# Query norms as row scalars on the scores in an eight-core hybrid decoder step

## The chip, the cores and the metric

The kernel is one inference step of a one-layer decoder trunk. It runs on the 8 cores of one Trainium2 chip. The cores share nothing while they run: each has its own slice of the tokens and its own queue of transfers. The metric is the device time of the slowest core in microseconds (us). Differences of less than about 0.3% (1.6 us here) can't be told from no change.

## The reference, cut to what matters

Each head's query and key vectors are normalised by their own root mean square before the scores are taken. A query's norm is one number for each token and head, and it multiplies the whole row of that query's scores.

```python
def rms_norm(x, gain):
    xf = x.astype(jnp.float32)
    return xf * lax.rsqrt(jnp.mean(xf * xf, axis=-1, keepdims=True) + EPS) * gain.astype(jnp.float32)
...
    q = rms_norm(q.reshape(heads), q_gain[:, None, :]) * (HEAD_DIM ** -0.5)
    k = rms_norm(k.reshape(heads), k_gain[:, None, :])
...
    s = jnp.einsum('brnqhe,brnkhe->brnhqk', qb, kc)
    s = jnp.where(valid[:, None], s, -jnp.inf)
    lse = jax.nn.logsumexp(s, axis=-1)
    p = jnp.exp(s - lse[..., None])
    o = jnp.einsum('brnhqk,brnkhe->brnqhe', p, vc)
```

There are three groups of four heads with windows and dilations (128,1), (512,4) and (2048,16). The three groups' outputs are combined by their softmax denominators, so one softmax over the keys of all three groups gives the combined result. Beside this run a pooling branch, gates, the same step for one sample token per core, and copies of the key and value state.

## The kernel before, in words

Each core has 256 prompt tokens of its own, in two blocks of 128, and one sample token, which stands twice behind them (columns 256 and 257, so 258 columns, `CW`). The work on the matrix engine is a list of 128 jobs (`JOBS`), each one product of 24 matmuls into one of three PSUM banks (`n % 3`); every engine walks the same list and does its own part at each job. The jobs in order: keys and values of group 0, of group 1, `U` (4), keys and values of group 2, `Q` (12, one for each group and head), `ZB` (4), `ZA` (4), then `GA` and `GB` in turn (16), `YA`/`YB` (16) and `Y` (8). `Q0` and `ZB0` are the numbers of the first `Q` and `ZB` job.

Every product needs its weights split in two: ScalarE copies the landed weights rounded (`weights_hi`, L673), and GpSimd (for `Q`, `ZB`, `ZA`) or VectorE subtracts to get the rest (L625, L897). SyncE issues all transfers in the order of the job list, and waits within that order. In the jobs `Q0`+3, +7 and +11 the matrix engine also multiplies the rows of one more modulation matrix (`gate(k)`, L1268), three, three and two pieces of 512 KB that land in `gate_in` (issued at L437).

A query job before the change: ScalarE squares the product out of PSUM into `sq` (L731). TensorE sums the squares over the 128 partitions of a head with a matrix of ones (`query_sum`, L1357), one job later, which gives the sum in every partition, 258 columns wide. ScalarE takes the root into `rsq` (L708), one job after the squares and behind that job's `weights_hi`. VectorE inverts it (`query_inverse`, L951) and multiplies it with the product and the gain into `QT` (`query_norm`, L959 and L961); only then is the product's bank free (`dve_freed`), for the product three jobs later.

The jobs `ZA`, `GA` and `GB` carry the attention as hooks: eight steps `s` of two jobs each, one step for a head and a block of tokens. At the even hook of a step TensorE multiplies the scores of all 1024 keys (640 of group 0, 256 of group 1, 128 of group 2) into two PSUM banks, VectorE subtracts the mask and takes the row's maximum in one instruction (`mask_max`, L1027) and negates the maximum (L1030), and ScalarE takes the exponential (L788). At the odd hook, behind the next product, TensorE transposes the probabilities (`probs_T`, L1409). The mask holds 0 or 1e30.

Where these things stand in job `n` of the list, first on ScalarE and then on VectorE:

```python
                    if n - 1 in QJ:
...
                        nc.scalar.activation(rsq[:, i % 2, :], bank(7)[:, 0:CW], ACT.Sqrt, bias=roots[:, 1:2]).then_inc(q_ms, 1)
...
                    if n - 2 in QJ:
                        query_norm(n - 2)
                    if n - 1 in QJ:
                        query_inverse(n - 1)
```

Of the kernel before, what the change touches and what calls it, by code (L numbers as in the profile page):

```python
# [28 lines left out]
P = 128  # L29
# [122 lines left out]
def build(nc, t):  # L152
    whole = ExitStack()
    with whole:
# [56 lines left out]
        rsq = sb("rsq", [P, 2, CW])  # L211
# [10 lines left out]
        mx, nm, psum_row, rinv = (tiny[:, 2 * i:2 * i + 2] for i in range(4))  # L222
# [28 lines left out]
        q_sq, q_sum, q_ms, q_rs = (sem(n) for n in ("q_sq", "q_sum", "q_ms", "q_rs"))  # L251
# [141 lines left out]
        with nc.Block() as block:  # L393
# [248 lines left out]
            def _(act):  # L642
# [41 lines left out]
                for n in range(len(JOBS)):  # L684
# [17 lines left out]
                    if n - 1 in QJ:  # L702

                        i = QJ[n - 1]
                        act.wait_ge(q_sum, i + 1)
                        if i >= 2:
                            act.wait_ge(dve_freed, freed_count[n - 3])
                        nc.scalar.activation(rsq[:, i % 2, :], bank(7)[:, 0:CW], ACT.Sqrt, bias=roots[:, 1:2]).then_inc(q_ms, 1)  # L708
# [17 lines left out]
                    elif n in QJ:  # L726
                        i = QJ[n]
                        act.wait_ge(proj_done, n + 1)
                        if i >= 2:
                            act.wait_ge(q_sum, i - 1)  # L730
                        nc.scalar.activation(sq[:, i % 2, :], bank(n % 3)[:, 0:CW], ACT.Square).then_inc(q_sq, 1)  # L731
# [85 lines left out]
            def _(dve):  # L817
# [130 lines left out]
                def query_inverse(n):  # L948
                    i = QJ[n]
                    dve.wait_ge(q_ms, i + 1)  # L950
                    nc.vector.reciprocal(rsq[:, i % 2, :], rsq[:, i % 2, :]).then_inc(q_rs, 1)  # L951

                def query_norm(n):

                    i = QJ[n]
                    dve.wait_ge(q_rs, i + 1)
                    g = JOBS[n]["f"] // HEADS
                    src, gain, power = bank(n % 3)[:, 0:CW], vec[:, 40 + g:41 + g], rsq[:, i % 2, :]
                    nc.vector.scalar_tensor_tensor(QT[:, i, OWN:], src[:, OWN:], gain, power[:, OWN:], ALU.mult, ALU.mult)  # L959
                    for b in range(2):  # L960
                        done = nc.vector.scalar_tensor_tensor(QT[:, i, b * P:(b + 1) * P].rearrange("p (j m) -> p j m", m=QUAD), by_residue(src)[:, b], gain,  # L961
                                                              by_residue(power)[:, b], ALU.mult, ALU.mult)
                    done.then_inc(dve_freed, 1)
# [55 lines left out]
                def mask_max(s):  # L1019
# [131 lines left out]
                for n in range(len(JOBS)):  # L1151
# [6 lines left out]
                    if n - 2 in QJ:  # L1158
                        query_norm(n - 2)
                    if n - 1 in QJ:  # L1160
                        query_inverse(n - 1)
# [66 lines left out]
            def _(pe):  # L1228
# [120 lines left out]
                def query_sum(n):  # L1349
# [3 lines left out]
                    if i:  # L1353
                        pe.wait_ge(q_ms, i)
                    else:
                        pe.wait_ge(smix_ready, 1)
                    nc.tensor.matmul(bank(7)[:, 0:CW], ones[:, :], sq[:, i % 2, :], start=True, stop=True).then_inc(q_sum, 1)  # L1357
# [121 lines left out]
                for n in range(len(JOBS)):  # L1479
# [22 lines left out]
                    if JOBS[n]["kind"] == "ZB":  # L1502
                        if JOBS[n]["f"] == 2:
                            pe.wait_ge(dve_freed, freed_count[last_of("Q")])
                            nc.tensor.transpose(bank(5)[0:GROUPS * HEADS, 0:E], QT[:, :, OWN], ident).then_inc(q12_done, 1)
# [139 lines left out]
```

## Time and profile before

| what | us |
|---|---|
| median of 3 runs (lowest to highest) | 538.67 (538.26 to 539.71) |
| the profiled execution | 542.64 |
| span of its slowest core, core 2 | 540.9 |
| spans of the eight cores | 526.8 to 540.9 |

The profile is of one execution. Its span is the time from the first to the last instruction of a core; the execution's own time is 1.74 us longer than the slowest core's span. Busy times overlap between engines, so they are not to be added up; what counts for an instruction is whether something waits for it.

### The profile page before, as it was taken

The numbers are of one execution on the slowest core, as the hardware profiler recorded it, in microseconds if no ns is written. First come the engines' busy times: TensorE is split into PE (matmuls) and PEld (weight loads), VectorE is DVE, ScalarE is ACT, GpSimd is POOL, SyncE is SP. The second block draws the span as 40 slices with busy tenths as digits, with TensorE's granted clock in tenths as the row PEclk, the third lists the DMA queues.
The fourth block names the chain that finished last, engine by engine and source line by source line (L and its number), as shares of the span: only waits on it lengthen the run. The fifth ranks groups of instructions, "written<-read, shape, count | busy, mean of one in ns | idle before, by whom it ended". The sixth has DMA issues, their size and how long they took to land.

```text
span 540.9 us, 9349 instructions; the slowest of 8 cores (526.8 to 540.9 us)
## 1 busy us (share of the span) xinstructions
PE 467.3 (86%) x3791; PEld 422.8 (78%) x3791; DVE 301.5 (56%) x472; ACT 213.3 (39%) x453; POOL 194.0 (36%) x146
## 2 busy tenths in 40 slices
PE   0554697999999978849999998799999999999877
PEld 0133596999889967748898997788999898999877
DVE  0556788395632699991332006657356455758831
ACT  3133244344551344422524234335475334573330
POOL 0004453147179699200000336545500000048770
PEclk9967697899999989969989999799999999999999
DMA  7999400102531433306764448965644542447431
GB/s 226 333 287 314 150 2 13 40 27 100 164 134 40 128 115 113 114 1 202 281 197 140 136 116 242 310 236 172 174 150 171 176 163 94 140 148 263 160 101 59
DMA packets 28634, 82.93 MB, mean 153 GB/s; under 512 B 4192, under 2 KB 13208, under 8 KB 26304
## 3 DMA queue, kind: packets, MB, share of 16 engines
q1 hardware_dynamic: 28592, 82.34, 47.5%
q8 instruction: 30, 0.49, 0.4%
q14 instruction: 12, 0.10, 0.1%
HBM read 76.49 MB, written 15.82 MB: 171 GB/s over the span
## 4 chain that ended last, share of the span: by engine, by line
PE 59%; DVE 19%; DMA 12%; issue 4%; ACT 3%; SPq 3%; DVEq 0%; ACTq 0%
PE ps L1235 16%; PE ps L1237 15%; PE ps L1236 15%; DMA ada_in<-in_ada 7%; DVE means_raw L987 3%; DMA w_raw<-in_ws 2%; PE ps L1428 2%; DVE xsq L1124 2%; DVE x_raw L853 2%; DVE hL L849 2%; PE ps L1391 2%; PE ps L1281 2%; DVE x_raw L877 1%; PE ps L1409 1%; SPq L461 1%
## 5 line engine op out<-in xcount | busy, mean ns | idle before, releaser
L625 POOL TENSOR_TENSOR wL<-w_raw,wH 128x1024 fp32r<-128x1024 f32 x36 | 87.2, 2437 | 220.4 <-ACT wH L673 220.4
L1235 PE MATMUL ps<-wH,hH 128*128 128x256 f32 x288 | 88.5, 307 | 16.6 <-DVE hL L873 12.3
L1235 PE MATMUL ps<-clsH,wH 128*128 128x258 f32 x288 | 86.6, 301 | 5.7 <-DVE QT L961 4.6
L673 ACT ACTIVATE wH<-w_raw 128x1024 fp32r<-128x1024 f32 (+1 forms) x68 | 80.9, 1203 | 24.8 <-DMA w_raw<-in_ws 24.8
L1236 PE MATMUL ps<-wH,hL 128*128 128x256 f32 x288 | 84.5, 294 | 0.0
L1237 PE MATMUL ps<-wL,hH 128*128 128x256 f32 x288 | 84.4, 293 | 0.0
L897 DVE TENSOR_TENSOR wL<-w_raw,wH 128x1024 fp32r<-128x1024 f32 (+1 forms) x32 | 53.1, 1665 | 54.0 <-ACT wH L673 54.0
L1237 PE MATMUL ps<-clsL,wH 128*128 128x258 f32 x288 | 83.0, 288 | 0.0
L1236 PE MATMUL ps<-clsH,wL 128*128 128x258 f32 x288 | 82.9, 288 | 0.0
L1235 PEld LDWEIGHTS ps<-wH,hH 128*128 128x128 f32 x288 | 58.3, 202 | 22.3 <-DVE hL L873 11.0
L1235 PE MATMUL ps<-wH,clsH 128*128 128x256 f32 x224 | 67.1, 300 | 0.0
L1236 PE MATMUL ps<-wH,clsL 128*128 128x256 f32 x224 | 65.2, 291 | 0.0
L1237 PE MATMUL ps<-wL,clsH 128*128 128x256 f32 x224 | 64.6, 289 | 0.0
L1235 PEld LDWEIGHTS ps<-clsH,wH 128*128 128x128 f32 x288 | 55.8, 194 | 10.6 <-issue 10.1
L1236 PEld LDWEIGHTS ps<-wH,hL 128*128 128x128 f32 x288 | 58.1, 202 | 0.3
L1237 PEld LDWEIGHTS ps<-wL,hH 128*128 128x128 f32 x288 | 58.0, 201 | 0.0
L1236 PEld LDWEIGHTS ps<-clsH,wL 128*128 128x128 f32 x288 | 56.0, 194 | 0.2
L1237 PEld LDWEIGHTS ps<-clsL,wH 128*128 128x128 f32 x288 | 56.1, 195 | 0.0
L1235 PEld LDWEIGHTS ps<-wH,clsH 128*128 128x128 f32 x224 | 44.3, 198 | 3.3 <-issue 3.3
L951 DVE RECIPROCAL rsq<-rsq 128x258 f32<-128x258 f32 x12 | 21.2, 1763 | 42.1 <-ACT rsq L708 42.1
L1237 PEld LDWEIGHTS ps<-wL,clsH 128*128 128x128 f32 x224 | 44.6, 199 | 0.0
L1236 PEld LDWEIGHTS ps<-wH,clsL 128*128 128x128 f32 x224 | 44.5, 199 | 0.0
(231 smaller groups left out, 914.8 us busy)
## 6 DMA issues: line engine op xcount, KB each, us to landing
w_raw<-in_ws SPq DMA_DIRECT2D x56, 512.0 KB, 4.1
w_raw<-in_ws SPq DMA_DIRECT2D x12, 1024.0 KB, 6.4
ada_in<-in_ada SPq DMA_DIRECT2D x8, 1024.0 KB, 15.3
out_skv<-in_state SPq DMA_DIRECT2D x39, 172.0 KB, 3.9
x_raw<-in_xc SPq DMA_DIRECT2D x3, 1536.0 KB, 20.2
gate_in<-in_gada SPq DMA_DIRECT2D x8, 512.0 KB, 7.7
out_skv<-in_state SPq DMA_DIRECT2D x24, 168.0 KB, 4.3
out_kv<-kst SPq DMA_DIRECT2D x14, 128.0 KB, 5.1
```

The costliest lines, as they stand in the source:

```text
L625: nc.gpsimd.tensor_tensor(slot_of(wL, n), slot_of(w_raw, n), f32(slot_of(wH, n)), ALU.subtract).then_inc(w_lo_pool, 1)
L673: nc.scalar.activation(slot_of(wH, n), slot_of(w_raw, n), ACT.Copy).then_inc(w_hi, 1)
L849: nc.vector.scalar_tensor_tensor(prompt(lo_piece(p, k), p), prompt(x_piece(p, k), p), addT[:, k, 0:1], prompt(f32(hi_piece(p, k)), p), ALU ...
L853: nc.vector.scalar_tensor_tensor(rows_k, rows_k, mulT[:, k, 0:1], prompt(rsx[:, 0:n].unsqueeze(1), p), ALU.mult, ALU.mult).then_inc(h_scal ...
L897: nc.vector.tensor_tensor(slot_of(wL, n), slot_of(w_raw, n), f32(slot_of(wH, n)), ALU.subtract).then_inc(w_lo, 1)
L951: nc.vector.reciprocal(rsq[:, i % 2, :], rsq[:, i % 2, :]).then_inc(q_rs, 1)
L987: done = nc.vector.scalar_tensor_tensor(means_raw[:, k, w * CW:w * CW + OWN], sums[w][:, 3:WIN], 1.0 / POOLS[w], at[:, 3:WIN, 3], ALU.mult ...
L1124: nc.vector.tensor_tensor(m32[f % 2], tA[f % 2], tB[f % 2], ALU.add).then_inc(m_sum, 1)
L1235: nc.tensor.matmul(out, sH, mvH, start=(i == 0), stop=False)
L1236: nc.tensor.matmul(out, sL, mvH, start=False, stop=False)
L1237: last = nc.tensor.matmul(out, sH, mvL, start=False, stop=(i == len(terms) - 1))
L1281: last = nc.tensor.matmul(out, ts[:, k, :], weights(w_raw, n, k), start=(k < 4), stop=(k >= 4))
```

## The change

The query's norm is no longer multiplied into `QT`. The product is copied out of PSUM times the gain alone, and the reciprocal root goes as a row scalar into the instruction that subtracts the mask: score times norm minus mask. For that, the sum of squares is needed with the tokens in the partitions, one column for each group, head and block: `query_sum` multiplies the squares, as the stationary operand, with one column of ones. The sample token's norm is done apart, from a copy of its column (`qs`). One root for all 36 columns is taken after the last query job. Since a row has three norms, one for each group, the mask instruction is cut in three.

```diff
-        rsq = sb("rsq", [P, 2, CW])
+        rq = sb("rq", [P, 3 * GROUPS * HEADS])
+        qs = sb("qs", [P, 3, GROUPS * HEADS])
...
-                    if n - 1 in QJ:
-
-                        i = QJ[n - 1]
-                        act.wait_ge(q_sum, i + 1)
-                        if i >= 2:
-                            act.wait_ge(dve_freed, freed_count[n - 3])
-                        nc.scalar.activation(rsq[:, i % 2, :], bank(7)[:, 0:CW], ACT.Sqrt, bias=roots[:, 1:2]).then_inc(q_ms, 1)
...
+                    if n == ZB0:
+                        act.wait_ge(q_sum, len(QJ) + 1)
+                        nc.scalar.activation(rq[:, :], bank(7)[:, 0:3 * GROUPS * HEADS], ACT.Sqrt, bias=roots[:, 1:2]).then_inc(q_ms, 1)
...
-                    dve.wait_ge(q_rs, i + 1)
+                    dve.wait_ge(q_sq, i + 1)
                     g = JOBS[n]["f"] // HEADS
...
+                    src = bank(n % 3)[:, 0:CW]
+                    nc.vector.tensor_copy(qs[:, 0, i:i + 1], src[:, OWN:OWN + 1])
+                    nc.vector.tensor_scalar(QT[:, i, 0:OWN].rearrange("p (b j m) -> p b j m", m=QUAD, j=CLASSES), by_residue(src), vec[:, 40 + g:41 + g], None,
+                                            ALU.mult).then_inc(dve_freed, 1)
+
+                def query_sample():
+
+                    dve.wait_ge(dve_freed, freed_count[last_of("Q")])
+                    nc.vector.tensor_tensor(qs[:, 1, :], qs[:, 0, :], qs[:, 0, :], ALU.mult).then_inc(qs_sq, 1)
...
+                def query_roots():
+
+                    dve.wait_ge(q_ms, 1)
+                    nc.vector.reciprocal(rq[:, :], rq[:, :]).then_inc(q_rs, 1)
+                    dve.wait_ge(q_rs, 1)
+                    dve.wait_ge(qs_ready, 1)
+                    nc.vector.tensor_tensor(qs[:, 2, :], qs[:, 2, :], rq[:, 2 * GROUPS * HEADS:], ALU.mult).then_inc(qs_ready, 1)
...
-                    nc.vector.tensor_tensor_reduce(sm[:, s % 2, :], all_scores, mask[:, step_of(s)[1], :], 1.0, -3e38, ALU.subtract, ALU.max,
-                                                   mx[:, s % 2:s % 2 + 1]).then_inc(s_masked, 1)
+                    for g, (a, b) in enumerate(((0, KEYS0), (KEYS0, KEYS0 + 2 * P), (KEYS0 + 2 * P, KEYS))):
+                        done = nc.vector.tensor_tensor_reduce(sm[:, s % 2, a:b], all_scores[:, a:b], mask[:, step_of(s)[1], a:b], rq[:, GROUPS * s + g:GROUPS * s + g + 1],
+                                                              -3e38, ALU.subtract, ALU.max, mx[:, s % 2, g:g + 1])
+                    done.then_inc(s_masked, 1)
                     dve.wait_ge(s_masked, s + 1)
-                    nc.vector.tensor_scalar(nm[:, s % 2:s % 2 + 1], mx[:, s % 2:s % 2 + 1], -1.0, None, ALU.mult).then_inc(max_neg, 1)
+                    nc.vector.tensor_reduce(nm[:, s % 2:s % 2 + 1], mx[:, s % 2, :], AX.X, ALU.max, negate=True).then_inc(max_neg, 1)
...
-                    nc.tensor.matmul(bank(7)[:, 0:CW], ones[:, :], sq[:, i % 2, :], start=True, stop=True).then_inc(q_sum, 1)
+                    g, h = divmod(JOBS[n]["f"], HEADS)
+                    for b in range(2):
+                        at = GROUPS * (2 * h + b) + g
+                        last = nc.tensor.matmul(bank(7)[:, at:at + 1], sq[:, i % 2, b * P:(b + 1) * P], ones[:, 0:1], start=True, stop=True)
+                    last.then_inc(q_sum, 1)
+                    if n == last_of("Q"):
+                        pe.wait_ge(qs_sq, 1)
+                        nc.tensor.matmul(bank(7)[:, 2 * GROUPS * HEADS:3 * GROUPS * HEADS], ones[:, :], qs[:, 1, :], start=True, stop=True).then_inc(q_sum, 1)
...
-                        pe.wait_ge(q_ms, len(QJ))
+                        pe.wait_ge(q_ms, 1)
```

VectorE's order at the first query jobs, before: `rsq` is the root, `QT` the normalised query, and each waits for what ScalarE made of the sums.

```order
L951 RECIPROCAL rsq<-rsq 128x258 [waits q_ms]
L959 SCALAR_TENSOR_TENSOR QT<-ps,vec,rsq 128x2 [waits q_rs]
L961 SCALAR_TENSOR_TENSOR QT<-ps,vec,rsq 128x128 x2
L951 RECIPROCAL rsq<-rsq 128x258 [waits q_ms]
L959 SCALAR_TENSOR_TENSOR QT<-ps,vec,rsq 128x2 [waits q_rs]
L961 SCALAR_TENSOR_TENSOR QT<-ps,vec,rsq 128x128 x2
```

The same place in the changed kernel:

```order
L953 COPY qs<-ps 128x1 [waits q_sq]
L954 TENSOR_SCALAR QT<-ps,vec 128x256
L953 COPY qs<-ps 128x1 [waits q_sq]
L954 TENSOR_SCALAR QT<-ps,vec 128x256
L953 COPY qs<-ps 128x1 [waits q_sq]
L954 TENSOR_SCALAR QT<-ps,vec 128x256
```

The bank is now emptied after the squares (`q_sq`), in the same job as the product, and no longer after the root of the sum, which ScalarE took a job later.

VectorE's order at one attention step, before (the second row reads the maximum out of the accumulator), and then in the changed kernel:

```order
L1027 ISA sm,tiny<-ps,mask 128x1024 [waits s_done]
L1027 ISA tiny 128x1
L1030 TENSOR_SCALAR tiny<-tiny 128x1 [waits s_masked]
```

```order
L1036 ISA sm,tiny<-ps,mask,rq 128x640 [waits s_done]
L1036 ISA tiny 128x1
L1036 ISA sm,tiny<-ps,mask,rq 128x256
L1036 ISA tiny 128x1
L1036 ISA sm,tiny<-ps,mask,rq 128x128
L1036 ISA tiny 128x1
L1040 TENSOR_REDUCE tiny<-tiny 128x1 [waits s_masked]
```

One pass over 1024 keys has become three over 640, 256 and 128, each with a pointer to its row scalar in `rq` and a read of the accumulator of its own, and the maximum of three numbers stands where the negation stood.

ScalarE's order at the first two `ZB` jobs in the changed kernel, where `gates` is the product's evacuation with the function Silu, `rq` the root for all 36 columns, and `wH` the rounded weights; before, one table load stood here and no root:

```order
ACT_TABLE_LOAD
L743 ACTIVATE gates<-ps 128x258 [waits proj_done]
ACT_TABLE_LOAD
L749 ACTIVATE rq<-ps,roots 128x36 [waits q_sum]
L675 ACTIVATE wH<-w_raw 128x1024 [waits w_landed2]
ACT_TABLE_LOAD
L743 ACTIVATE gates<-ps 128x258 [waits proj_done]
```

The root now needs its table between two uses of Silu, which makes two table loads more.

## Rows read from the trace of the kernel before

**Rows 1.** Spans and mean granted TensorE clock of two of the cores.

```profile
core 2: 540.9 us, clock 0.943
core 7: 536.3 us, clock 0.957
```

**Rows 2.** Core 2, two stages: length, busy of PE, PEld, DVE, ACT, POOL, PEclk, DMA share, GB/s.

```profile
318.70:372.80 54.10, 48.45 (x377) 43.58 (x377) 32.63 (x49) 21.52 (x39) 28.09 (x13) 0.94 0.78 240
389.00:478.50 89.50, 89.50 (x765) 79.36 (x762) 52.04 (x93) 45.11 (x65) 0.93 (x1) 1.00 0.44 147
```

**Rows 3.** Waits of TensorE on core 2, 300 to 388 us: total, times, longest.

```profile
PE ps L1235 <- DVE QT L961: 4.6, 2, 2.7
```

**Rows 4.** Waits of TensorE on core 7, 300 to 382 us: total, times, longest.

```profile
PE ps L1268 <- DMA gate_in<-in_gada: 2.7, 2, 2.1
PE ps L1235 <- DVE QT L961: 2.0, 2, 1.3
```

**Rows 5.** Chain of work on core 2 around 331 us: start, us, what.

```profile
325.58 6.09 DMA w_raw<-in_ws
...
333.14 1.77 DVE rsq L951
...
336.90 0.36 PE ps L1235
```

**Rows 6.** The same chain on core 2, sums and pool products at jobs' ends.

```profile
354.08 0.63 PE ps L1357 x2
...
361.27 0.43 PE ps L1357 x2
...
364.60 0.43 PE ps L1357 x2
...
386.73 0.43 PE ps L1374 x2
```

**Rows 7.** Core 2, all engines in order of time, the first attention step.

```profile
389.10 1.22 DVE L1027 CUSTOM_DVE_ANT_0 sm<-ps,mask 128x1024 f32<-128x1024 f32 x1 [0.89 <-PE ps L1396]
390.25 0.08 DVE L1027 DVE_READ_ACCUMULATOR2_ANT tiny<- 128x1 f32 x1
390.36 0.15 DVE L1030 TENSOR_SCALAR tiny<-tiny 128x1 f32<-128x1 f32 x1
...
390.55 1.15 ACT L788 ACTIVATE sm<-sm,tiny 128x1024 f32<-128x1024 f32 x1 [2.10 <-DVE tiny L1030]
391.61 0.18 ACT L788 ACTIVATION_READ_ACCUMULATOR sm<-sm,tiny 128x1 f32 x1
...
391.83 0.28 PE L1237 MATMUL ps<-clsL,wH 128*128 128x258 f32 x1
391.85 0.90 PEld L1409 LDWEIGHTS ps<-const,sm 128*128 128x128 f32 x8
```

**Rows 8.** Core 7, SyncE in order of time: start, us, issues.

```profile
332.02 1.03 SPq L399 DMA_DIRECT2D w_raw<-in_ws  x2
333.10 2.88 SPq L437 DMA_DIRECT2D gate_in<-in_gada  x3
```

**Rows 9.** Core 7, TensorE in order of time, third gate piece; idle time in brackets.

```profile
346.17 0.64 PE L1268 MATMUL ps<-gate_in,scT 128*32 128x256 f32 x8 [0.65 <-DMA gate_in<-in_gada]
```

**Rows 10.** Core 7, the stretch behind that piece, columns as in rows 2.

```profile
347.10:350.50 3.40, 3.40 (x17) 3.30 (x16) 2.25 (x3) 1.70 (x3) 1.02 (x1) 0.50 0.97 288
```

**Rows 11.** Core 2, SyncE in order of time: the same three gate issues.

```profile
339.60 1.66 SPq L437 DMA_DIRECT2D gate_in<-in_gada  x3
```

**Rows 12.** Core 2, VectorE groups by form: count, busy us, mean ns, idle before.

```profile
L1035 DVE COPY PT<-ps 128x512 f32<-128x512 f32 x8 | 5.5, 683 | 0.0
...
L1045 DVE TENSOR_SCALAR o_sb<-ps,tiny 128x128 f32<-128x128 f32 x8 | 2.8, 350 | 8.1 <-issue 5.4 <-PE ps L1430 1.3 <-DVE tiny L1040 1.3
```

**Rows 13.** Core 2, ScalarE in order of time around the first `ZB` jobs.

```profile
373.96 1.28 ACT L750 ACT_TABLE_LOAD   x1
375.25 0.39 ACT L750 ACTIVATE gates<-ps 128x258 f32<-128x258 f32 x1
```

More of the change, by code:

```diff
@@ L221, in build @@
         tA, tB, m32 = ([mix_tmp[:, (2 * i + n) * CW:(2 * i + n + 1) * CW] for n in range(2)] for i in range(2 + 1))
-        mx, nm, psum_row, rinv = (tiny[:, 2 * i:2 * i + 2] for i in range(4))
+        nm, psum_row, rinv = (tiny[:, 2 * i:2 * i + 2] for i in range(1, 4))
+        mx = tiny[:, 58:64].rearrange("p (s g) -> p s g", g=GROUPS)
         sc, pT = tiny[:, 8:20], tiny[:, 20:32]
@@ L250, in build @@
         k_out = [sem(f"k_out{i}") for i in range(3)]
-        q_sq, q_sum, q_ms, q_rs = (sem(n) for n in ("q_sq", "q_sum", "q_ms", "q_rs"))
+        q_sq, q_sum, qs_sq, q_ms, q_rs, qs_ready = (sem(n) for n in ("q_sq", "q_sum", "qs_sq", "q_ms", "q_rs", "qs_ready"))
         win_ready, mx_raw, mx_hi, mx_lo, mx_lo_pool, late_in, urows_ready, smix_done, smix_ready, pool_done, pool_biased, b_gated = (sem(n) for n in (
@@ L730, in _ @@
                             act.wait_ge(q_sum, i - 1)
-                        nc.scalar.activation(sq[:, i % 2, :], bank(n % 3)[:, 0:CW], ACT.Square).then_inc(q_sq, 1)
+                        nc.scalar.activation(sq[:, i % 2, 0:OWN].rearrange("p (b j m) -> p b j m", m=QUAD, j=CLASSES), by_residue(bank(n % 3)),
+                                             ACT.Square).then_inc(q_sq, 1)
                     elif kind in ("U", "ZB", "ZA", "GA", "GB"):
@@ L946, in key_norm, with query_evac @@
                     done.then_inc(kst_ready, 1)
-                def query_inverse(n):
+                def query_evac(n):
                     i = QJ[n]
[L950 to L955, printed above, removed]
-                    dve.wait_ge(q_rs, i + 1)
-                    g = JOBS[n]["f"] // HEADS
[L958 to L963, printed above, removed]
+                    dve.wait_ge(q_sq, i + 1)
+                    g = JOBS[n]["f"] // HEADS
+                    src = bank(n % 3)[:, 0:CW]
+                    nc.vector.tensor_copy(qs[:, 0, i:i + 1], src[:, OWN:OWN + 1])
+                    nc.vector.tensor_scalar(QT[:, i, 0:OWN].rearrange("p (b j m) -> p b j m", m=QUAD, j=CLASSES), by_residue(src), vec[:, 40 + g:41 + g], None,
+                                            ALU.mult).then_inc(dve_freed, 1)
@@ new lines, in query_sample @@
+                def query_sample():
+                    dve.wait_ge(dve_freed, freed_count[last_of("Q")])
+                    nc.vector.tensor_tensor(qs[:, 1, :], qs[:, 0, :], qs[:, 0, :], ALU.mult).then_inc(qs_sq, 1)
+                    by_group = lambda ap: ap.rearrange("p (g h) -> p g h", g=GROUPS)
+                    nc.vector.tensor_tensor(by_group(qs[:, 2, :]), by_group(qs[:, 0, :]), vec[:, 40:40 + GROUPS].unsqueeze(2).to_broadcast([P, GROUPS, HEADS]),
+                                            ALU.mult).then_inc(qs_ready, 1)
@@ L1157, in _ @@
                         key_norm(n - 1)
-                    if n - 2 in QJ:
-                        query_norm(n - 2)
                     if n - 1 in QJ:
-                        query_inverse(n - 1)
+                        query_evac(n - 1)
+                    if n == ZB0:
+                        query_sample()
+                    if n == ZB0 + 1:
+                        query_roots()
                     if n == THIRD_AT:
@@ L1352, in query_sum @@
                     pe.wait_ge(q_sq, i + 1)
-                    if i:
-                        pe.wait_ge(q_ms, i)
-                    else:
+                    if i == 0:
                         pe.wait_ge(smix_ready, 1)
-                    nc.tensor.matmul(bank(7)[:, 0:CW], ones[:, :], sq[:, i % 2, :], start=True, stop=True).then_inc(q_sum, 1)
+                    g, h = divmod(JOBS[n]["f"], HEADS)
[6 more added lines that the diff above has]
+                        nc.tensor.matmul(bank(7)[:, 2 * GROUPS * HEADS:3 * GROUPS * HEADS], ones[:, :], qs[:, 1, :], start=True, stop=True).then_inc(q_sum, 1)
                 def sample_mix():
@@ L1503, in _ @@
                         if JOBS[n]["f"] == 2:
-                            pe.wait_ge(dve_freed, freed_count[last_of("Q")])
-                            nc.tensor.transpose(bank(5)[0:GROUPS * HEADS, 0:E], QT[:, :, OWN], ident).then_inc(q12_done, 1)
+                            pe.wait_ge(qs_ready, 2)
+                            nc.tensor.transpose(bank(5)[0:GROUPS * HEADS, 0:E], qs[:, 2, :], ident).then_inc(q12_done, 1)
                     if JOBS[n - 1]["kind"] == "ZB" and n:
```

## The prediction

> **What bounds the kernel now.** I read the spans of the cores first [rows 1]: the slowest of this execution is core 2, 4.6 us behind core 7, so a gain on one core alone counts only while that core is the slowest. Then TensorE's busy time by stage [rows 2]. In the attention stage (389.0 to 478.5 us on core 2) TensorE is busy for all of its 89.5 us at full clock; nothing that shortens another engine's work there can help, and anything that makes TensorE wait costs all of it. In the query stage (318.7 to 372.8) it is busy 48.45 of 54.10 us. The waits say why: core 2 lost 4.6 us in two waits for the normalised queries [rows 3], core 7 lost 2.0 us that way and 2.7 us to the gate pieces' transfers [rows 4].
>
> The chain shows one such wait [rows 5]. A weight transfer issued at 325.58 took 6.09 us; ScalarE, which splits weights in the order of jobs, could take the root of an earlier sum only behind it. The reciprocal began at 333.14, and the product that needs the bank at 336.90. There one of the two waits of [rows 3] ended.
>
> The same dependence shows where no large wait stands [rows 6]. From 361.27 to 364.60 a job takes 3.33 us. From the end of the gate piece at 354.08 to 386.73 there are nine jobs and 1.0 us of gate matmuls: (386.73 - 354.08 - 1.0) / 9 = 3.52 us a job. So the stage's second half loses 9 x 0.19 = 1.7 us in small pieces, which I put down to the same dependence.
>
> **What the change removes.** Twelve reciprocals of 1.77 us [rows 5] and three more VectorE instructions a job become a copy of one column and one multiplication of 256 columns. VectorE was not busy enough for that to matter by itself. What matters is the order: the bank is free after the squares, in the product's own job, so neither the sum, the root nor the next job's weight transfer stands before it. Of a product's two conditions, its own split weights and the bank of three jobs ago, the first now always comes last, since ScalarE squares right behind that weight copy and GpSimd has still to subtract. I take all waits for `QT` as gone.
>
> What TensorE does for the sum hardly changes. Before: 0.43 us [rows 6]. Now two fp32 matmuls with 128 x 128 squares stationary and one moving column. The nearest row is the transposes' weight loads, eight passes in 0.90 us [rows 7], so four passes are 0.45 us: 12 x 0.02 = 0.2 us more at most.
>
> **Where the gain goes.** The stage has a second clock, the gate pieces. SyncE issues them late because it issues all day: on core 7 the three began at 333.10, straight behind other issues [rows 8], and the third landed for matmuls at 346.17 [rows 9], and TensorE waited for them [rows 4]. No wait for a query stands in that queue's way, so the pieces land when they did, and on core 7 the 2.0 us saved before them are waited out there. The half-clock stretch behind them [rows 10] stays too. What core 7 keeps is the second half, up to 1.7 us; its first job there runs at half clock and hides some of that, so I take 1.4 us (bounds 0.5 and 2.0).
>
> Core 2 keeps more. Its gate pieces were issued by 341.26 [rows 11]. Core 7's third was in use 10.2 us after its issues ended (346.17 - 335.98), so core 2's would be ready by 351.5 at the latest, against about 353.5 (354.08 less the piece's own 0.6) when TensorE got to it; an estimate for the earliest is 349. That is 2 to 4.5 us, and 1.7 behind it: 3.7 to 6.2, and I take 5.
>
> **What the change adds, first: the mask.** Each of the eight steps runs through a chain with nothing to spare [rows 7]: mask and maximum from 389.10, negated maximum to 390.51, exponential and its sum to 391.79, and the weight load of the first transpose at 391.85. The last matmul of the product between began at 391.83, and these follow each other every 0.12 us (24 in a job of 3.33 less a sum of 0.43 [rows 6]), so TensorE would have been ready for the transpose at 391.95 and began it at 391.96 (391.85 and the load ahead of it). The chain and the product end together. Whatever the mask takes longer is TensorE's wait, eight times.
>
> Price of a step. Before, 389.10 to 390.51: 1.41 us, of which the pass to the read's start is 1.15. The negation of one element is all fixed cost, 0.15; the pass of 1024 at 1.22 then has 1.07 of streaming (1.05 ns a column) and as much fixed, of which 0.07 overlaps the next instruction (390.25 against 390.32). The copy from PSUM without a pointer has 0.683 - 512 x 1.05 ns = 0.15 fixed, the multiplication with a pointer scalar 0.350 - 128 x 1.05 ns = 0.22 [rows 12]. Three passes with pointers: 1.07 + 3 x (0.22 - 0.07) = 1.52, or 0.37 more than 1.15. Two more accumulator reads of 0.08 come to 0.02 if they overlap as the pass does and 0.16 if not. The small maximum is like the negation, 0.15. So 0.39 to 0.53 a step; without any price for the pointer 3 x 0.07 less, 0.18. I take 0.42, nearest to the rows with a pointer from PSUM: 8 x 0.42 = 3.4 us (bounds 1.4 and 4.2, that is 0.18 and 0.53 a step).
>
> The Trainium skill, Vector Engine (DVE) Microarchitecture Reference, section on measured stream behaviour, puts the fixed cost at about 75 ns for each further instruction after queue overlap. By that alone, two more passes and two more reads would be 0.30 us a step and 2.4 us in all, and the time would be 539.7. The one pass that this trace has, with 0.08 between its streaming time and the next start, agrees with it [rows 7]; no row here shows a pass with a pointer.
>
> **Second: the root.** After ZB0's product (time 0) ScalarE evacuates it, loads a table (1.28 us [rows 13]), takes the root of 36 columns (less than the 0.39 of an evacuation), splits weights and loads a table again. The root is ready near 0.4 + 1.28 + 0.4 = 2.1 us; the pool product that needs its bank follows the next product, at 3.3. The cover is that product; were it gone the price would be 2.1 us. The second load delays ZB1's evacuation by 1.28 us at most; its bank is wanted two jobs later. I take nothing (bounds 0 and 1).
>
> For table loads the Trainium skill, ScalarE: Activation LUTs, section What ACT_TABLE_LOAD costs, states 1283 ns and a drain of about 1380 ns behind it. This trace has the load at 1.28 us and the next instruction 0.01 us after it [rows 13], so no drain shows; with one, the root would come near 3.5 us and the pool product 0.2 us late, once.
>
> **Sum.** On a core like 7: -1.4 + 3.4 = +2.0. On core 2: -5 + 3.4 = -1.6. In the profiled execution core 2 would go from 540.9 to 539.3 and core 7 from 536.3 to 538.3, so the execution from 542.64 to about 541.0. But that execution is 3.97 us above the median of the runs, near the 4.6 us that core 2 is behind core 7. I read the median as a run whose slowest core is like core 7: 538.67 + 2.0 = **540.7 us**, own range 539.5 to 541.8.
>
> **Rivals.**
> - **The slowest core of a timed run is one with long query waits.** Then late weights, which differ from core to core, give back 3.7 to 6.2 us there: 538.67 - 1.6 = 537.1, as far as 535.9. It decides once the query stage gives more than 5.0 us. For it: core 2. Against: core 7 loses 2.0 us that way [rows 4] and its gate pieces take that back, and a core helped this much hands its place to the next slowest.
> - **The three passes cost little more than one.** No pointer price: 0.18 a step with reads that overlap and 0.32 with reads that do not, so 1.4 to 2.6, less the 1.4 of the stage: 538.7 to 539.9, no change that can be told. For it: no row has this instruction with a pointer. Against: the pointer row [rows 12].
> - **The gate wait grows into clock.** Cores that now wait 1.5 to 2 us for queries and then little for the pieces wait longer in one place; core 7's half-clock stretch [rows 10] cost about 1.7 us. A further one on the slowest core puts 1.7 on top of the forecast: 542.4.
>
> **How the numbers follow.** The forecast has 0.48 (slower by over 0.3% in 0.38, within in 0.10). Long query waits 0.24 (faster 0.16, within 0.08). Cheap passes 0.18 (within 0.12, faster 0.04, slower 0.02). Clock 0.10 (slower 0.08, within 0.02). Faster 0.20, same 0.32, slower 0.48. The bound of 0.3% is 1.6 us, about what a measurement of this kernel can tell from no change. The range from 536.6 to 542.6 takes in the second and third case and most of the fourth.
>
> **What would show it.** The three mask passes with their reads and the maximum take 1.8 to 1.95 us a step; the transposes' weight load waits for ScalarE's exponential by about 0.4 us eight times, and the attention stage grows by some 3.4 us. No product waits for `QT`. The waits for the gate pieces grow on the cores that had waits for `QT`. Jobs behind them take 3.33 us. I am wrong if TensorE does not wait in the attention stage, if the gate pieces are issued or land some us earlier, or if the slowest core's query stage shrinks by 5 us.

## The result and the profile after

The changed kernel took 545.07 us (544.18 to 547.33, 4 runs) against 538.46 (537.92 to 539.71, 4 runs): a ratio of 1.0126, interval 1.009 to 1.0162. It is slower. Measured again beside three of the experiments, the ratio was 1.0069 (1.0039 to 1.0099). The forecast of 540.7 would have been 1.0038, the top of its range (541.8) 1.0058. The first measurement lies clear above that top; the second has its value above it, but not its whole interval. Runs in which one die was slow as a whole are left out of every ratio and mean.

The time is that of the slowest of eight cores, which changes from run to run. Two steadier measures serve beside it. One is the mean span of the eight cores, averaged over the timed runs: it has a standard error of 0.2 to 0.3 us. The other is the length of a stage, from the last matmul of one product to that of another, as a mean over the eight cores of a profiled execution. The query stage here reaches from the first query product to the product ahead of the first attention step, the attention stage from there over 17 products.

| us | before | after | after, second profile |
|---|---|---|---|
| first to eighth query product | 28.31 | 25.14 | 25.01 |
| eighth to ninth, with three gate pieces | 7.37 | 13.46 | 12.74 |
| ninth query product to the first attention step | 29.04 | 28.49 | 28.45 |
| query stage | 64.72 | 67.09 | 66.20 |
| attention stage | 92.01 | 94.38 | 94.37 |

Both stages lost: 2.37 and 2.37 us in the first profile, 1.48 and 2.36 in the second. The mean span in the second measurement rose by 3.83 us (standard error 0.28), which agrees with the sum of the latter two.

The loss is general, and not that of one core: the eight spans of the profiled execution have a mean of 531.6 us before and 536.1 after. Single cores move either way [rows 1]: core 7 fell, but core 0 went from 526.9 to 537.6.

```profile
core 0: 537.6 us, clock 0.946
...
core 2: 542.4 us, clock 0.943
...
core 7: 530.6 us, clock 0.955
```

TensorE's waits from 300 to 386 us, on core 2 and then on core 0 (line, what it waited for, total, times, longest). The wait for `QT` [rows 3] is gone from both. In its place stands one for the gate pieces, on core 2 too, which had none worth a row before.

```profile
PE ps L1280 <- DMA gate_in<-in_gada: 5.7, 3, 3.8
```

```profile
PE ps L1280 <- DMA gate_in<-in_gada: 4.6, 3, 2.1
PE ps L1370 <- ACT sq L726: 1.9, 1, 1.9
```

The pieces themselves on core 2, TensorE in order of time (start, us, operation, idle time before it): 3.84 us of idling, then two shorter waits.

```profile
343.90 1.00 PE L1280 MATMUL ps<-gate_in,scT 128*32 128x256 f32 x8 [3.84 <-DMA gate_in<-in_gada]
345.98 1.08 PE L1280 MATMUL ps<-gate_in,scT 128*32 128x256 f32 x8 [1.08 <-DMA gate_in<-in_gada]
347.84 1.08 PE L1280 MATMUL ps<-gate_in,scT 128*32 128x256 f32 x8 [0.78 <-DMA gate_in<-in_gada]
```

A piece takes 1.00 to 1.08 us where 0.64 stood [rows 9]. The stretches of core 2 say why: columns as in [rows 2], length, busy times, PEclk after POOL. From 344.00 to 354.20 the granted clock was 0.50, the lower of the two levels, 1.2 GHz. The attention stage is at full clock as before, but TensorE is busy for 93.75 of 94.38 us; in [rows 2] it was busy throughout.

```profile
333.80:343.90 10.10, 6.26 (x53) 6.05 (x52) 2.14 (x6) 3.75 (x6) 5.09 (x3) 1.00 0.84 239
344.00:354.20 10.20, 8.34 (x49) 5.81 (x50) 0.55 (x2) 1.20 (x2) 4.85 (x3) 0.50 0.88 265
383.28:477.66 94.38, 93.75 (x780) 80.87 (x779) 55.74 (x127) 46.76 (x67) 1.74 (x2) 1.00 0.44 143
```

Every core of the changed kernel has such a stretch at the pieces, of 6.8 or 10.2 us in each profile. Core 0, whose longest wait there was 2.1 us, has one of 10.2. Before, five cores had none between the first query product and the end of the attention stage, cores 1 and 7 one of 3.4 us [rows 10], core 2 two of 3.4.

The mask at one attention step, core 0 in order of time; it answers to [rows 7].

```profile
383.15 0.89 DVE L1036 CUSTOM_DVE_ANT_0 sm<-ps,mask,rq 128x640 f32<-128x640 f32 x1 [0.89 <-PE ps L1413]
...
383.96 0.08 DVE L1036 DVE_READ_ACCUMULATOR2_ANT tiny<- 128x1 f32 x1
383.96 0.48 DVE L1036 CUSTOM_DVE_ANT_0 sm<-ps,mask,rq 128x256 f32<-128x256 f32 x1
...
384.36 0.08 DVE L1036 DVE_READ_ACCUMULATOR2_ANT tiny<- 128x1 f32 x1
384.36 0.35 DVE L1036 CUSTOM_DVE_ANT_0 sm<-ps,mask,rq 128x128 f32<-128x128 f32 x1
...
384.63 0.09 DVE L1036 DVE_READ_ACCUMULATOR2_ANT tiny<- 128x1 f32 x1
384.75 0.16 DVE L1040 TENSOR_REDUCE tiny<-tiny 128x1 f32<-128x3 f32 x1
...
384.94 1.15 ACT L787 ACTIVATE sm<-sm,tiny 128x1024 f32<-128x1024 f32 x1 [2.44 <-DVE tiny L1040]
...
386.24 0.86 PEld L1426 LDWEIGHTS ps<-const,sm 128*128 128x128 f32 x8 [0.28 <-ACT sm L787]
```

From 383.15 to 384.91 are 1.76 us, against 1.41 before. The second and third pass begin at the very start of the read of the accumulator in front of them, so the two further reads cost nothing. The transposes' weight load then waits 0.28 us for the exponential. Each of the eight steps has such a wait, on every core; in the grouped rows of core 2 over the stage (count, busy, mean ns, idle before; before, this group had idle 0.0):

```profile
L1426 PEld LDWEIGHTS ps<-const,sm 128*128 128x128 f32 x64 | 6.9, 140 | 2.2 <-ACT sm L787 2.2
```

### The profile page after: what moved, and what is told of

Its sections match the earlier page's. It is cut to its first block, busy times and chain, and to the rows that moved or that the text cites. A ratio compares the mean times of both kernels' runs of the same rounds, so it can differ in the third digit from the quotient of the medians.

```text
span 542.4 us, 9384 instructions; the slowest of 8 cores (530.6 to 542.4 us)
## 1 busy us (share of the span) xinstructions
PE 471.4 (87%) x3817; PEld 425.2 (78%) x3817; DVE 280.0 (52%) x484; ACT 211.4 (39%) x444; POOL 193.6 (36%) x146
## 4 chain that ended last, share of the span: by engine, by line
PE 59%; DVE 20%; DMA 11%; ACT 5%; issue 4%; SPq 1%; DVEq 0%; ACTq 0%
PE ps L1247 16%; PE ps L1249 14%; PE ps L1248 14%; DMA ada_in<-in_ada 5%; DVE means_raw L995 4%; PE ps L1445 2%; DVE sm L1036 2%; DMA gate_in<-in_gada 2%; DVE x_raw L852 2%; DVE hL L848 2%; ACT sm L787 2%; PE ps L1426 2%; DVE xsq L1134 2%; PE ps L1408 2%; DVE x_raw L876 1%
## 5 line engine op out<-in xcount | busy, mean ns | idle before, releaser
L1249 PE MATMUL ps<-wL,clsH 128*128 128x256 f32 x224 | 64.4, 288 | 0.0
L712 ACT ACTIVATE sq<-ps 128x128 f32<-128x128 f32 x64 | 17.0, 272 | 58.5 <-PE ps L1249 58.5
```

Of the source, the lines that this page charges most:

```text
L712: nc.scalar.activation(sq[:, i % 2, cols], bank(n % 3)[:, cols], ACT.Square, accum_out=kss[:, i % 3, hl:hl + 1]).then_inc(k_sq, 1)
L1249: last = nc.tensor.matmul(out, sH, mvL, start=False, stop=(i == len(terms) - 1))
```

## The experiments

The theory after the result had two halves: the passes over the scores cost the attention stage 2.4 us, and in the query stage the time saved is waited out at the gate pieces, where TensorE's idling brings the granted clock down and so costs more than it saved. The rival was the prediction's own account of the query stage (saved time waited out, clock unchanged), with a longer chain elsewhere, or slower transfers, as the cause of the loss. The expectations below call the theory A, and say beside B or C what a rival would mean for that run.

**Each half alone.** `mask3` is the kernel before with the three passes, each with a pointer to a column of ones, and the queries normalised as before. `mask3_imm` has the same three passes with the constant 1.0 in the pointer's place.

```diff
+                    for g, (a, b) in enumerate(((0, KEYS0), (KEYS0, KEYS0 + 2 * P), (KEYS0 + 2 * P, KEYS))):
+                        done = nc.vector.tensor_tensor_reduce(sm[:, s % 2, a:b], all_scores[:, a:b], mask[:, step_of(s)[1], a:b], ones[:, 0:1],
...
+                    nc.vector.tensor_reduce(nm[:, s % 2:s % 2 + 1], mx[:, s % 2, :], AX.X, ALU.max, negate=True).then_inc(max_neg, 1)
```

> The kernel before with the mask instruction alone cut in three, each pass with a pointer to a column of ones; the queries are normalised as before, so the output is the reference's. Theory A (two losses: the mask chain, and the wait for the gate pieces in one place at a lower clock): the attention stage grows by 8 x 0.30 = 2.4 us as in the changed kernel, nothing else moves, 538.5 + 2.4 = 541. Theory C (the whole loss of 6.6 us sits in the attention stage): 545. If the passes cost nothing: 538.5.

> The kernel before with the mask in three passes that have the constant 1.0 in place of a pointer; everything else as before. It prices the pointer. From the changed kernel's profile, a pass with a pointer has 0.21 us of fixed cost, one without 0.15: three pointers are 0.18 of the 0.30 us a step, so the attention stage should be 92.0 + 8 x 0.12 = 93.0 us. If the pointer costs nothing and the loss is in the passes themselves: 94.4, as in the changed kernel.

`mask3`: ratio 1.0025 (0.9985 to 1.0066), mean span +2.57 us (0.38), attention stage 94.38: all of the attention stage's loss, with the query stage at 65.06. `mask3_imm` was profiled once: attention stage 92.93. So the cut into three costs 0.92 us and the pointers 1.45, or 0.12 and 0.18 a step. Its steps on VectorE, core 0:

```profile
380.63 0.82 DVE L1029 CUSTOM_DVE_ANT_0 sm<-ps,mask 128x640 f32<-128x640 f32 x1 [0.89 <-PE ps L1399]
381.38 0.08 DVE L1029 DVE_READ_ACCUMULATOR2_ANT tiny<- 128x1 f32 x1
381.38 0.42 DVE L1029 CUSTOM_DVE_ANT_0 sm<-ps,mask 128x256 f32<-128x256 f32 x1
...
381.72 0.29 DVE L1029 CUSTOM_DVE_ANT_0 sm<-ps,mask 128x128 f32<-128x128 f32 x1
...
382.05 0.16 DVE L1033 TENSOR_REDUCE tiny<-tiny 128x1 f32<-128x3 f32 x1
```

Each pass is 0.06 us shorter than with a pointer (0.82 against 0.89, 0.42 against 0.48, 0.29 against 0.35): three times that is the 0.18. With the constant the chain, from 380.63 to 382.21, is 1.58 us, 0.17 more than the 1.41 of one pass.

`q_only` is the changed kernel with one pass over all scores and the constant 1.0 in place of the row scalars, so it leaves out the norm of the prompt's queries. Its time is that of the query half.

```diff
-                    for g, (a, b) in enumerate(((0, KEYS0), (KEYS0, KEYS0 + 2 * P), (KEYS0 + 2 * P, KEYS))):
...
+                    nc.vector.tensor_tensor_reduce(sm[:, s % 2, :], all_scores, mask[:, step_of(s)[1], :], 1.0, -3e38, ALU.subtract, ALU.max,
```

> The changed kernel with the mask in one pass again, without row scalars: the prompt's queries stay without their norm in the scores (this part of the computation is left out). It is the query stage's part of the change alone. Theory A: the attention stage is back at 92.0 us for its 17 jobs, the gate wait with its half clock stays, so about 545 - 2.4 = 542.7. Theory C: 538.5 or less.

Ratio 1.0012 (0.998 to 1.0044), mean span +1.44 us (0.38), attention stage 92.02, query stage 65.99. The query half alone doesn't gain; by the mean span it loses, though less than the expected 542.7, which was counted from the 545 of the first measurement. With `mask3` it makes 1.44 + 2.57 = 4.01, against 3.83 for the whole change: the halves add up. All eight cores have half-clock stretches of 3.4 to 10.2 us. TensorE's wait on core 2:

```profile
PE ps L1278 <- DMA gate_in<-in_gada: 4.3, 3, 3.0
```

**Is it the idling that costs the clock?** `fill` keeps TensorE at work ahead of the three pieces, with matmuls of ones whose result nobody reads. The transfers and the order of the pieces stay; the idling goes.

```diff
+                        if n == Q0 + 7:
+                            pe.wait_ge(kT_evac, len(KJ))
+                            for _ in range(16 if k == GATE_BUFS else 5):
+                                nc.tensor.matmul(bank(6)[:, 0:P], ones[:, :], ones[:, :], start=True, stop=True)
```

> The changed kernel with matmuls that nothing reads put ahead of the second set of gate pieces: 16 (some 3.5 us) ahead of the first, 5 (some 1.1 us) ahead of each of the other two. They fill the time in which TensorE waits for these pieces. Theory A, its clock part: the pieces land as before, the granted clock stays at full, and the jobs behind take 3.3 us instead of about 5 for the first: 545 - 3 to 5 = 540 to 542. Theory B (the clock has no part, only the landing counts): 545 or, where the filling runs past the landing, more.

Ratio 1.0044 (1.0013 to 1.0075), mean span +3.05 us (0.27). No core has a half-clock stretch in either stage. TensorE on core 2 at the pieces, and the stretch around them (columns as in [rows 2]):

```profile
339.83 3.73 PE L1512 MATMUL ps<-ones 128*128 128x128 f32 x32
343.49 0.64 PE L1280 MATMUL ps<-gate_in,scT 128*32 128x256 f32 x8
344.06 1.38 PE L1512 MATMUL ps<-ones 128*128 128x128 f32 x10
345.37 0.64 PE L1280 MATMUL ps<-gate_in,scT 128*32 128x256 f32 x8
```

```profile
339.80:349.00 9.20, 9.20 (x88) 7.60 (x87) 1.10 (x4) 2.79 (x5) 4.68 (x2) 1.00 1.00 350
```

The transfers are as busy as at the half-clock stretch of the changed kernel (DMA share 1.00 against 0.88), and the clock stays at 1.00: it is TensorE's own idling, not the traffic, that takes it down. The last piece landed 31.8 us after the first query product, as in the changed kernel (31.6), and from there to the end of the job's product it took 5.4 us instead of 7.0, as means over the cores. The 1.6 us between them is not the whole price of the clock, since the unread matmuls ran past that landing, by 1.2 us in the mean and 3.2 on core 1. From the start of the last piece to the end of the product it took 4.2 us on every core, against 6.9 in the changed kernel (6.7 in the second profile): the price is 2.7 us a core (2.6). The Trainium skill, TensorE: Matmul & The Clock Gate, Part 1, says that the lower clock is the default and that activity releases it; these rows agree. What the experiment does not give back is the wait itself: the query stage is 65.54, still not below the 64.72 of before, since the pieces come when they come and the filling adds 1.2 us behind them. Taking the price from the changed kernel's stage gives an estimate of what it would take at full clock: 67.09 - 2.7 = 64.4 us, or 66.20 - 2.6 = 63.6, both under 64.72; `fill` itself without its 1.2 us would be at 64.3. By this estimate the low clock is what turns the query half's gain into a loss.

**Taking the pieces out of the way.** `gate_late` is the changed kernel with the second set of pieces used two query jobs later, and the third set later in proportion. `before_gate_late` does the same to the kernel before.

```diff
-        GATE_LOAD = {first_of("U") + 5: range(GATE_BUFS), Q0 + 4: range(GATE_BUFS, 2 * GATE_BUFS), Q0 + 8: range(2 * GATE_BUFS, KT)}
-        GATE_RUN = {Q0 + 3: range(GATE_BUFS), Q0 + 7: range(GATE_BUFS, 2 * GATE_BUFS), Q0 + 11: range(2 * GATE_BUFS, KT)}
-        GATE_BIAS = ZB0
+        GATE_LOAD = {first_of("U") + 5: range(GATE_BUFS), Q0 + 4: range(GATE_BUFS, 2 * GATE_BUFS), Q0 + 10: range(2 * GATE_BUFS, KT)}
+        GATE_RUN = {Q0 + 3: range(GATE_BUFS), Q0 + 9: range(GATE_BUFS, 2 * GATE_BUFS), ZB0 + 1: range(2 * GATE_BUFS, KT)}
+        GATE_BIAS = ZB0 + 2
```

> The changed kernel with the second set of gate pieces used two jobs later (after the tenth query job instead of the eighth), the third set loaded and used two jobs later too, and the gate's rows turned two jobs later. Theory A (TensorE arrives at pieces that are not there and then runs at half clock): with 6.7 us more time the pieces are there, no wait and no half clock, and the query stage falls from 67 us to about 58, the time to about 545 - 8 = 537. Theory B (the transfers are what is slow, and a wait only moves): the wait goes on to the third set or to the weights, and the time stays above 542.

> The kernel before with the second set of gate pieces used two jobs later and the third two jobs later, as in the run with the changed kernel. Theory A: the kernel before loses only some 2 to 3 us a core at these pieces, since its waits for the queries have used up most of that time already; query stage from 64.7 us to about 62.5, time 538 - 2 = 536. If the query waits and the gate wait were one and the same time, hidden in each other: no change, 538.

`gate_late`: ratio 1.0001 (0.9963 to 1.0039), mean span -0.80 us (0.33), query stage 61.02, attention stage 94.38. Only cores 0 and 4 keep a half-clock stretch, of 3.4 us each. The query stage does not come to the expected 58: the wait for the pieces is gone, but for 0.3 us on core 7, and on five cores TensorE waits 1.1 to 3.6 us for the squares. `before_gate_late`: ratio 0.9974 (0.9943 to 1.0006), mean span -0.80 (0.35), query stage 63.15. So once the pieces no longer stand in the way, the row scalars do shorten the query stage, by 2.1 us, about what the mask then takes back in the attention stage (2.4).

**The waits for `QT` without the mask's price.** `early_gate` keeps the norm in the queries: VectorE empties the bank with the gain right after the squares, and multiplies `QT` by the inverse root in place later; the pieces come late as above.

```diff
+                    nc.vector.tensor_scalar(QT[:, i, 0:OWN].rearrange("p (b j m) -> p b j m", m=QUAD, j=CLASSES), by_residue(src), gain, None,
+                                            ALU.mult).then_inc(dve_freed, 1)
...
+                    dve.wait_ge(dve_freed, freed_count[n])
+                    nc.vector.tensor_tensor(QT[:, i, :], QT[:, i, :], rsq[:, i % 2, :], ALU.mult).then_inc(q_normed, 1)
```

> The kernel before with the change's order without its row scalars: a query's product leaves its bank right behind the squares, times the gain, into its place in SBUF, and the inverse root, wide as before, is multiplied there later; the mask stays one pass; the gate pieces are used two jobs later. Theory A: attention stage 92.0 us, query stage about 61 as in the changed kernel with late gate pieces: 538 - 3.7 = 534. If VectorE, which now has some 3 us of work a query job, holds the banks again: query stage 63 or more, 536 to 538.

Ratio 0.9982 (0.9954 to 1.0011), mean span -1.21 us (0.32), attention stage 92.00, query stage 63.48, as the second of the two expectations had it, and no better than the 63.15 of `before_gate_late`. VectorE and ScalarE on core 2 show the new bound: a reciprocal and a multiplication take 2.9 us a job together, the root waits 7.0 us in all for `QT`, and behind it in ScalarE's queue wait the squares, for which TensorE waits (3.0 us a core in the mean, against 1.7 in `gate_late`). On six cores TensorE also waits 0.7 to 2.0 us for the gate rows, which VectorE copies out late (L924), 1.1 us in the mean. The two together are 2.3 of the 2.5 us by which the stage is longer than in `gate_late`.

```profile
L952 DVE RECIPROCAL rsq<-rsq 128x258 f32<-128x258 f32 x12 | 21.0, 1753 | 0.0
L959 DVE TENSOR_TENSOR QT<-QT,rsq 128x258 f32<-128x258 f32 x12 | 14.1, 1178 | 0.4
```

```profile
L708 ACT ACTIVATE rsq<-ps,roots 128x256 f32<-128x256 f32 x12 | 5.5, 462 | 7.8 <-DVE QT L959 7.0 <-PE ps L1364 0.8
```

**The changed kernel again**, unedited, beside these:

> The changed kernel as it stands, beside the others on one chip. The means over the eight cores of the stages in the first profile say +2.4 us in the attention stage and +2.4 in the query stage. Theory A (both terms and nothing else): 538 + 4.7 = 542.7, give or take what the slowest of eight cores varies. If the first comparison's 6.6 us holds: 544.5 or more, and a third place of loss is to be found.

Ratio 1.0069 (1.0039 to 1.0099), mean span +3.83 us (0.28). The first measurement's four runs have a mean span of 536.45 us, these 534.70. That difference of 1.75 us isn't explained by anything tried here.

**A version that beats both.** The stage's loss is the chain behind the last score, so `split` shortens it. It is `gate_late` with the matmuls of a step in another order: first all that goes into the second of the two banks, the 512 columns of group 0 last. VectorE masks the second bank while TensorE fills the first.

```diff
-                    dve.wait_ge(s_done, s + 1)
+                    dve.wait_ge(s_most, s + 1)
...
+                    for i, (g, a, b) in enumerate(((0, 512, KEYS0), (1, KEYS0, KEYS0 + 2 * P), (2, KEYS0 + 2 * P, KEYS), (0, 0, 512))):
+                        if i == 3:
+                            dve.wait_ge(s_done, s + 1)
...
+                    last.then_inc(s_most, 1)
+                    nc.tensor.matmul(bank(3), q(0), k0[:, 0:512], start=True, stop=True).then_inc(s_done, 1)
```

> The changed kernel with the second set of gate pieces used after the tenth query job, as in gate_late, and with the scores of a step issued in another order: the bank with the last 128 columns of group 0, group 1 and group 2 first, the 512 columns of group 0 last. VectorE masks the first bank in three passes while TensorE writes the second, and the fourth pass waits alone for the last matmul. By the theory that the attention stage lost 2.4 us because the chain from the last score to the exponential grew past what the products of the next job cover, the chain after the last score falls from 1.76 us to about 1.0 us (a pass of 512 columns, its read, the reduce), and the stage comes back to the 92.0 us of before, not below it, since TensorE waited for nothing there before (idle 0.0 ahead of the transposes). With a query stage near 61 us the time would be about 3.7 us under before, a ratio near 0.993. By the rival that more instructions on VectorE, not the chain, cost the time, the stage stays at 94.4 us or grows, and the ratio is about 0.998.

> The same as split, with the second set of gate pieces one query job later again and the third set's loads one job later. By the theory that what is left of the gate wait (1.4 us a core in gate_late) and the half-clock stretches on two of its cores come from pieces that still land after their turn, both go, the query stage falls from about 61 to about 59.5 us, and the ratio is about 0.990. By the rival that the third set then lands too late, the wait moves to the stage between the twelfth query job and the first attention step, which grows over 18.4 us by what the query jobs save.

`split`: 535.29 us against 538.07, ratio 0.9938 (0.9914 to 0.9962), mean span -3.84 us (0.28), query stage 60.85, attention stage 91.97 against the 94.38 of `gate_late`. That is faster than both kernels, and close to the expected ratio of 0.993. One step on core 2, in order of time:

```profile
396.11 0.43 PE L1414 MATMUL ps<-K2T,QT 128*32 128x128 f32 x8
...
396.46 1.13 PE L1416 MATMUL ps<-K0T,QT 128*128 128x512 f32 x2
396.60 0.35 DVE L1038 CUSTOM_DVE_ANT_0 sm<-ps,mask,rq 128x128 f32<-128x128 f32 x1 [0.79 <-PE ps L1414]
...
396.88 0.48 DVE L1038 CUSTOM_DVE_ANT_0 sm<-ps,mask,rq 128x256 f32<-128x256 f32 x1
...
397.28 0.35 DVE L1038 CUSTOM_DVE_ANT_0 sm<-ps,mask,rq 128x128 f32<-128x128 f32 x1
...
397.63 0.75 DVE L1038 CUSTOM_DVE_ANT_0 sm<-ps,mask,rq 128x512 f32<-128x512 f32 x1
...
398.42 0.16 DVE L1042 TENSOR_REDUCE tiny<-mx 128x1 f32<-128x4 f32 x1
```

Three of four passes now lie beside the matmul of 1.13 us. From the last pass to the end of the maximum are 0.95 us instead of 1.76, with one pass more. The rival, that more instructions on VectorE cost the time, falls. The transposes wait for nothing in the stage any more (grouped row, as above), on any core, so a shorter chain would not bring the stage below its 92.0:

```profile
L1428 PEld LDWEIGHTS ps<-const,sm 128*128 128x128 f32 x64 | 7.2, 141 | 0.0
```

`split_later` puts the second set of pieces one more query job later:

```diff
+        GATE_LOAD = {first_of("U") + 5: range(GATE_BUFS), Q0 + 4: range(GATE_BUFS, 2 * GATE_BUFS), Q0 + 11: range(2 * GATE_BUFS, KT)}
+        GATE_RUN = {Q0 + 3: range(GATE_BUFS), Q0 + 10: range(GATE_BUFS, 2 * GATE_BUFS), ZB0 + 1: range(2 * GATE_BUFS, KT)}
```

Ratio 1.0016 (0.9991 to 1.004), mean span -0.25 us (0.28), attention stage 91.97, query stage 64.45: 3.6 us of `split`'s gain are lost again. Neither theory had that right. The premise was wrong: in `split` TensorE does not wait for the pieces on any core, and in `split_later` it waits for them 0.7 us in the mean, 1.6 on core 4. What grows is the wait for the squares, from 1.8 us a core to 3.4; on core 7 these stand behind weights that have not landed (TensorE's wait there, then ScalarE in order of time). The rival has a smaller part: behind the twelfth query product the stage grew by 0.8 us.

```profile
PE ps L1372 <- ACT sq L726: 4.9, 2, 3.3
```

```profile
346.84 1.06 ACT L675 ACTIVATE wH<-w_raw 128x1024 fp32r<-128x1024 f32 x1 [7.03 <-DMA w_raw<-in_ws]
347.80 0.36 ACT L726 ACTIVATE sq<-ps 128x256 f32<-128x256 f32 x1
```

Five of its cores have half-clock stretches again, behind those waits. Why the weights come later there wasn't separated: the pause that the pieces make after the tenth product may be what lets the weights catch up.

## Why the prediction was wrong

The sign of the whole was right, by the mask alone. In the query stage the sign, the size and the reason were not: -1.4 us was forecast, and +2.4 and +1.5 were measured.

- **Waits for `QT` gone:** right. No product waits for it, and the stage up to the eighth product is 3.2 us shorter, against the 2.0 seen on core 7 [rows 4].
- **"No wait for a query stands in that queue's way, so the pieces land when they did":** right within 1.1 us. As a mean over the cores, the last of the three landed 30.5 us after the first query product before, and 31.6, 31.0 and 30.6 in the two profiles of the changed kernel and in `q_only`. What was saved ahead of them was indeed waited out; why they landed up to 1.1 us later stays open, and that is a part of the stage's loss.
- **"The half-clock stretch behind them stays too":** this step failed. It took the stretch of core 7 for a property of the pieces, where it is one of the idling in front of them. The trace of before has this on core 2, which never waited for the second set of pieces: its two half-clock stretches stand behind its two waits for `QT`, the second of them so (TensorE in order of time, then the stretch, columns as in [rows 2]):

```profile
348.02 0.52 PE L1235 MATMUL ps<-clsH,wH 128*128 128x258 f32 x1 [2.71 <-DVE QT L961]
```

```profile
348.06:351.47 3.41, 3.41 (x16) 3.41 (x17) 2.40 (x4) 0.00 (x0) 1.41 (x1) 0.50 1.01 288
```

With some 3 us more of idling every core got it, and longer: from the landing to the end of the product 5.2 us became 7.0 (6.8 in the second profile), a term of 1.8 us that the forecast put at nothing. The rival named it, with a chance of 0.10 and one stretch of 1.7 us on the slowest core. The place was right, and so was the price of one stretch: before, the last piece and the product behind it took 5.7 us on cores 1 and 7, against 4.2 on the cores at full clock. But the stretches came on all cores and were two to three times as long, 2.7 us a core in place of 1.5.
- **"What core 7 keeps is the second half, up to 1.7 us", taken as 1.4:** mis-sized. The ninth product to the first attention step is 0.55 us shorter. The 0.19 us a job above 3.33 is lost to queries only in the query jobs; the `ZB` and `ZA` jobs behind them, from the twelfth query product on, went from 18.48 us to 18.40. This miss of 0.85 us, the 1.8 of the clock and the 1.1 of the later landing took the stage's -1.4 to +2.4 (0.8, 1.6 and 0.5 took it to +1.5 in the second profile).
- **The mask, 8 x 0.42 = 3.4:** right in mechanism, mis-sized: 2.37, or 0.30 a step, inside the bounds of 1.4 and 4.2. The pass's price fits: a chain longer by 0.35. I had 0.37 for the passes, 0.02 to 0.16 for the reads, and took 0.42. The slack was 0.05 and not zero. The Trainium skill, Vector Engine (DVE) Microarchitecture Reference, section on measured stream behaviour, puts about 75 ns on each further instruction, from which the prediction worked out 2.4. That is the measured sum, but not by its parts: the two passes with a constant agree (0.17 us in `mask3_imm`), the two reads cost nothing, and the pointers 0.06 us a pass.
- **Query sums, root and table loads at nothing:** right. From the ninth to the twelfth query product are 10.1 us, and 10.0 in `fill`, where the clock stays full (3.34 a job), and the stage with the root and two more table loads did not grow.
- **The slowest core is like core 7:** it did not matter which core was taken, since the stages grew on all of them. Core 2 alone was expected to gain 1.6 us; its span rose by 1.5, though the spans of single cores differ by more than that from one execution to the next.

In the second measurement the sum is +1.48 + 2.36 = 3.84 us; in the prediction's terms -1.4 + 3.4 = +2.0. The misses in the query stage, the clock (1.6) above all, then the second half (0.8) and the landing (0.5), are the larger ones, and the mask's lower price (1.0) hid a part of them.

## What to carry to other kernels

A wait that is removed ahead of a later arrival turns into a longer wait there, and such a wait on TensorE can cost more than its length, when the matmuls behind it run at the lower clock, as they did on every core here: look for what the saved time meets next, and move that too. Where a chain through other engines ends together with the product that covers it, every instruction added behind the last score is paid at each step. Order the matmuls so that most of that chain runs beside the last of them.

## What the runs showed of the hardware

A read of VectorE's accumulator and the next pass start at the same time (both at 383.96 us above). A multiplication of 12 columns out of two SBUF tensors took 1.88 us, ending with the subtraction of GpSimd that had started before it, while the same engine's multiplication from PSUM beside it took 0.47. The rows are of the changed kernel, core 2, in order of time:

```profile
366.32 2.40 POOL L627 TENSOR_TENSOR wL<-w_raw,wH 128x1024 fp32r<-128x1024 f32 x1 [0.95 <-ACT wH L675]
366.36 0.47 DVE L954 TENSOR_SCALAR QT<-ps,vec 128x256 f32<-128x256 f32 x1
366.87 1.88 DVE L960 TENSOR_TENSOR qs<-qs 128x12 f32<-128x12 f32 x1
368.67 0.16 DVE L962 TENSOR_TENSOR qs<-qs,vec 128x12 f32<-128x12 f32 x1
```

TensorE did not wait for it here. The in-place multiplication of `early_gate`, 258 columns out of two SBUF tensors, took 0.43 us each time that no instruction of GpSimd ran beside it, and up to 2.66 where one did; there it stood on the path.
